# Which picks of an expert lookup are weighted on TensorE, and a last tile stored in two parts

### What does this kernel compute?

```python
eidx = jnp.take_along_axis(cidx, fpos, axis=-1)
g = jax.nn.softmax(fv, axis=-1)
u = u_tab[eidx]
act = jax.nn.gelu(jnp.einsum('td,thkd->thk', xb, u).astype(jnp.float32), approximate=False)
return jnp.einsum('thk,thkd->td', (g * act).astype(xb.dtype), v_tab[eidx])
...
x = x + g2 * peer(h2, peer_w_query[l], peer_sub_keys[l], peer_u[l], peer_v[l])
return rmsnorm_2(x, final_g)
```

### What was edited?

After the 36th pick, five of eight picks (instead of four) are weighted on TensorE, and so are picks 33 and 35; the very last pick, 511, goes to VectorE. The last tile's final scaling is done in two halves of 512 columns, each stored by its own DMA.

```diff
 def on_pe(n):
-    return n >= EARLY and n % 2 == 1
+    return (n in (EARLY - 3, EARLY - 1) or n >= EARLY and n % 8 in (1, 3, 4, 6, 7)) and n < NPICK - 1
...
-            for t in range(T):
+            for t in range(T - 1):
                 sp.wait_ge(fin_ok, t + 1)
                 sp.dma_start(out[t * P:(t + 1) * P, :], acc[t % 2]).then_inc(stored, 16)
-            sp.wait_ge(stored, 16 * T)
+            for half in range(2):
+                cols = slice(half * D // 2, (half + 1) * D // 2)
+                sp.wait_ge(fin_ok, T + half)
+                sp.dma_start(out[(T - 1) * P:T * P, cols], acc[(T - 1) % 2][:, cols]).then_inc(stored, 16)
+            sp.wait_ge(stored, 16 * (T + 1))
...
-                    dve.scalar_tensor_tensor(out=a, in0=a, scalar=ssf[:, 2:3], in1=fgrow, op0=ALU.mult, op1=ALU.mult)\
-                       .then_inc(fin_ok, 1)
+                    for cols in (slice(0, D),) if t < T - 1 else (slice(0, D // 2), slice(D // 2, D)):
+                        dve.scalar_tensor_tensor(out=a[:, cols], in0=a[:, cols], scalar=ssf[:, 2:3], in1=fgrow[:, cols],
+                                                 op0=ALU.mult, op1=ALU.mult).then_inc(fin_ok, 1)
```

### Where does the old version spend its time?

One profiled execution on the slowest core, in us unless ns is written; L12 is line 12 of the kernel. 1 busy time (PEld: TensorE's weight loads), 2 busy tenths in 40 slices (PEclk: granted clock), 3 DMA queues, 4 the chain that ended last, 5 costly groups with the idle time before them and its releaser, 6 DMA issues.

```text
span 2753.0 us, 20245 instructions
## 1 busy us (share of the span) xinstructions
PE 2146.2 (78%) x6216; PEld 996.3 (36%) x6216; DVE 1735.2 (63%) x3703; ACT 770.9 (28%) x2121; POOL 614.3 (22%) x540
## 2 busy tenths in 40 slices
PE   5999999999999999999899555556565566555555
PEld 3454555444444444454478212122121222112211
DVE  6344455211124305125579999999999999989987
ACT  2022364010000002222333333343333333333332
POOL 0000000000000000000024444444444444444443
PEclk9999999999999999999999677767776777766676
DMA  9521011211236421201159999999999999999997
GB/s 372 214 112 62 31 62 40 83 61 61 91 149 258 173 78 75 87 36 62 46 227 368 409 426 414 413 408 414 421 420 387 409 420 423 418 389 414 425 412 321
DMA packets 85495, 694.57 MB, mean 252 GB/s; under 512 B 9488, under 2 KB 9488, under 8 KB 10512
## 3 DMA queue, kind: packets, MB, share of 16 engines
q0 software_dynamic: 77184, 587.24, 52.1%
q1 hardware_dynamic: 7200, 98.57, 9.4%
q10 hardware_dynamic: 1008, 7.54, 0.7%
HBM read 691.21 MB, written 2.10 MB: 252 GB/s over the span
## 4 chain that ended last, share of the span: by engine, by line
PE 46%; DMA 23%; DVE 21%; issue 6%; POOL 2%; ACT 1%; POOLq 0%; DVEq 0%; ACTq 0%
PE PS L472 21%; DMA arena<-in_peer_uv,arena 17%; PE PS L502 8%; DVE arena L1820 7%; DMA ring<-in_peer_uv,arena 4%; PE PS L1007 4%; DVE arena L1808 3%; PE PS L1053 3%; DVE ring L1808 3%; POOL arena L1893 2%; PE PS L657 2%; PE PS L677 1%; PE PS L666 1%; PE PS L1028 1%; DVE arena L429 1%
## 5 line engine op out<-in xcount | busy, mean ns | idle before, releaser
L1346 PE MATMUL PS<-ring,arena 128*128 128x512 f32 x472 | 376.9, 945 | 361.6 <-ACT arena L1507 330.7
L1893 POOL DMA_INDIRECT arena<-in_peer_uv,arena x276 | 331.2, 1200 | 829.8 <-DVE arena L1790 479.5
L1346 PE MATMUL PS<-arena 128*128 128x512 f32 x480 | 319.6, 807 | 160.3 <-ACT arena L1507 159.9
L472 PE MATMUL PS<-arena,ring 128*128 128x512 f32 x832 | 364.6, 597 | 4.2 <-ACTq L318 2.4
L1808 DVE CUSTOM_DVE_ANT_0 arena<-arena 128x1024 f32<-128x1024 f32 x276 | 334.9, 1228 | 47.5 <-DMA arena<-in_peer_uv,arena 46.5
L1893 POOL DMA_INDIRECT ring<-in_peer_uv,arena x236 | 269.9, 1144 | 370.9 <-DVE arena L1820 277.7
L1346 PEld LDWEIGHTS PS<-ring,arena 128*128 128x128 f32 x472 | 121.7, 284 | 598.0 <-ACT arena L1507 492.7
L1500 ACT ACTIVATE arena<-arena 128x1 f32<-128x1 f32 x512 | 103.7, 203 | 820.1 <-DVE arena L1808 819.6
L1808 DVE CUSTOM_DVE_ANT_0 ring<-ring,arena 128x1024 f32<-128x1024 f32 x236 | 283.4, 1223 | 58.0 <-DMA ring<-in_peer_uv,arena 54.5
L472 PE MATMUL PS<-hT,ring 128*128 128x256 f32 (+1 forms) x944 | 308.3, 488 | 6.3 <-ACT hT L349 3.6
L1346 PEld LDWEIGHTS PS<-arena 128*128 128x128 f32 x480 | 114.4, 255 | 365.9 <-ACT arena L1507 250.9
(11 more groups left out here) (296 smaller groups left out, 2351.8 us busy)
## 6 DMA issues: line engine op xcount, KB each, us to landing
ring<-in_wstream SPq DMA_DIRECT2D x46, 2048.0 KB, 7.6
arena<-in_ada POOLq DMA_DIRECT2D x24, 2048.0 KB, 8.8
arena<-in_peer_uv,arena POOLq DMA_INDIRECT x276, 8.1
ring<-in_peer_uv,arena POOLq DMA_INDIRECT x236
xT<-in_xT ACTq DMA_DIRECT2D x1, 2048.0 KB, 14.3
arena<-in_alibi ACTq DMA_DIRECT2D x1, 2048.0 KB, 11.7
result<-arena SPq DMA_DIRECT2D x4, 512.0 KB, 8.6
arena<-in_subkeys ACTq DMA_DIRECT2D x1, 1024.0 KB, 4.9
```

The source lines that it names most:

```text
L472: ins = pe.matmul(o, l, r, start=(a == 0), stop=(a == len(lhs) - 1))
L1346: ins = pe.matmul(bank(6 + b), diag[:, k % NDIAG, :], rows[slot_of(n)][:, D + b * 512:D + (b + 1) * 512], start=opens, stop=closes)
L1893: pool.indirect_dma_start(rows[j], None, ap["peer_uv"], bass.IndirectOffsetOnAxis(ap=eidx[:, t, e:e + 1], axis=0)).then_inc(landed[j], 16)
```

### How fast was the old version?

| | before |
|---|---|
| median of 3 runs | 2750.32 us (2749.73 to 2753.46) |
| the profiled execution | 2754.86 us, span 2753.0 us |
| TensorE busy | 2146.2 us (78%) |
| VectorE busy | 1735.2 us (63%) |
| ScalarE busy | 770.9 us (28%) |
| indirect gathers | 587.24 MB in their queue (with other software transfers), 52.1% of 16 engines' span |
| longest part of the chain that ended last | TensorE 46%, DMA 23%, VectorE 21% |

### Faster or slower?

Change in run time: -0.48%.

The changed kernel takes 2738.56 us (median of 6 runs, 2736.97 to 2741.62) beside 2750.89 us for the kernel before on the same chip. The ratio is 0.9952, with a 95% interval of 0.9942 to 0.9962: 10 to 16 us, or about half a per cent, faster. The profiled execution of the changed kernel took 2738.54 us, its span 2736.7 us.

What follows compares the result with a forecast made beforehand. The prediction took saturated DMA transfers and a nearly full VectorE to share the limit in the gather stage. From 2750 us it took 15 us for the changes of tile and 3 us for the end: 2732 us, range 2715 to 2747 us.

Steps and rivals of the forecast that it cites:

- Most of the relief becomes idle time: Gather stage: of 78 us of VectorE work taken away, most lies beside saturated transfers and wins no time.
- The changes of tile give the gain: Gather stage, three changes of token tile: VectorE lags there; with stage start and end, 30 us at most, 15 us likely.
- the weaker start of the stage: Start of the gather stage: counted within the 30 us that could be won at most, without its own size.
- the 3 x 7 us of the forecast: Three changes of tile: a 200 us stretch with one needs 78 x 0.09 = 7 us more than an undisturbed one.
- The floor of 2.47 us a pick: Gather stage, undisturbed 2200 to 2400 us: 81 picks at 421 GB/s; no pick can fall below 2.47 us.
- TensorE still waits at each change for the previous tile's sum: Changes of tile: TensorE waits until VectorE has taken the previous sum, so 15 us is likely rather than 30 us.
- The end gives 3 us: Kernel's end: VectorE's own last addition removes a 2.23 us wait; scaling and storing in halves saves about 0.5 us.
- The strongest way to lose: Gather stage: paired products queue on TensorE, ScalarE waits, weights are held up; 2% of the stage, 2775 us; slower 0.08.
- its price of 3.8 us a product: TensorE in the gather stage: four matmuls of 949 ns per product; five in eight picks take 19.0 of 19.8 us.

### Why was the prediction right, and where its sizes were off?

The forecast was 2732 us, faster, in a range of 2715 to 2747 us; 2738.56 us were measured. The direction and the main mechanism held; the size did not: about 18 us of gain were forecast and 12 us measured, so a third of it did not come.

The main cause of the outcome is that VectorE, which could not keep up with the transfers around the changes of token tile, has 65 us less to do. The kernel before with VectorE's addition of one pick in eight cut to 8 columns, TensorE's work untouched, became 7.4 us faster (5 to 10 by its interval); the changed kernel with as much VectorE work put back, TensorE's five of eight picks kept, lost all but 3.0 us (0 to 6) of its gain.

- *Most of the relief becomes idle time, since the transfers are saturated inside the tiles.* Right. Between the changes of tile, 387 picks took 966.1 us before and 964.7 us after. With a further 180 us of VectorE work cut out of the changed kernel, all picks took 1311.3 instead of 1312.1 us. The Trainium skill's "DMA: Bandwidth & Descriptors" (section Bandwidth) gives 425 GB/s as the highest rate it measured for loads from HBM on a single core; the trace agrees, with 426 GB/s in the best slices and 418 to 421 GB/s sustained.
- *The changes of tile give the gain: with the weaker start of the stage and its end 30 us as the most, 15 us as likely.* The place was right: the three changes of tile hold 10.7 of the 13.5 us that the picks gained in the profile. The term was mis-sized: the choice of picks alone, with the end as before, measured 10.2 us (7 to 14). The step that failed is what the 30 us counted beside the changes. At 2.50 us a pick the three changes lost 22 us before (242.3 us for 88 picks), close to the 3 x 7 us of the forecast, and half of that was won. The start and the end of the stage gave nothing: picks 0 to 48 took 147.3 us before and 149.0 after, picks 408 to 511 took 255.8 and 255.6. The floor of 2.47 us a pick, from 81 gathers issued in 200 us, was a little low too. A count of 81 in a window can be off by one at its edges; the 421 GB/s of the same window make it 2.49 us, and over the 387 picks inside the tiles it was 2.50 us before, 2.49 after, and 2.50 with VectorE all but free of additions.
- *TensorE still waits at each change for the previous tile's sum.* Right: that wait went from 30.6 us in all to 25.5 us, and the dip at the change of tile is as deep as it was (367 GB/s); the kernel only comes out of it sooner.
- *The end gives 3 us: 2.2 by the last pick's own addition, 0.5 by the two stores.* The sum was met in the trace, from the start of the last dot product to the end 13.68 for 16.34 us, and the part after the start of the scaling shrank by 0.45 us. The attribution was wrong. VectorE's wait for the last product was so long because that product took 3.65 us, near the clock's lower level. With the new choice of picks and the old end it took 1.98 us, and the end was 1.7 us shorter with no change to its code; the last pick's own addition and the two stores add the other 1.0 us. With every second pick on TensorE as before and the end alone changed, VectorE has three additions (4.06 us) after the last dot product, and the kernel took 2752.47 us, no faster.
- *The strongest way to lose: products queue on TensorE and hold up the weights.* It didn't happen, and its price of 3.8 us a product, 19.0 us in a cycle of 19.8, was too high from the start: 3.78 us is a product at the clock's lower level throughout. The 949 ns are the mean length of one matmul, and matmuls overlap: on four of the eight buffers 372 of them kept TensorE busy for 298.2 us, 3.2 us for the four of a product, and on the other four buffers 372 for 246.9 us, 2.7 us a product. That makes about 14.7 us of the cycle. After the change it was less, about 12.5 us (946 matmuls in 590.2 us), as TensorE got busier and its granted clock rose. Some queuing came: GpSimd's waits for TensorE's products grew from 49 to 77 us, the lines below against 48.4 and 0.6 us before, without slowing the gathers.

The waits of the changed kernel from 1420 to 2735 us (engine and line, what was waited for, us in total, times, longest):

```profile
DVE arena L1812 <- DMA arena<-in_peer_uv,arena: 89.9, 96, 2.4
DVE ring L1812 <- DMA ring<-in_peer_uv,arena: 57.5, 54, 2.2
POOL arena L1898 <- PE PS L1350: 46.0, 42, 2.2
...
POOL ring L1898 <- PE PS L1350: 31.4, 30, 4.1
PE PS L1350 <- DVE arena L1833: 25.5, 3, 8.8
```

What stays open: relief of VectorE alone gave 7.4 us and the choice of picks 10.2 us. The intervals overlap, so the 3 us between them may be noise, or the faster last product (1.7 us in the trace), or the earlier release of buffers by TensorE. The two early picks on TensorE were not tried alone; in the profile the 1.4 us won by pick 36 are gone by pick 48.

### What carries over to other kernels?

Where a saturated transfer and a nearly full engine share the limit, an engine's relief is worth only what that engine loses in its worst stretches; find them (here the changes of tile, 10.7 of 13.5 us) and take the pace between them, over many items, as the floor. An end is a chain of few instructions that depends on the order of the work ahead of it: count what is left on each engine after the last arrival, for each order, and price TensorE's last product at either level of its clock (here 1.98 and 3.65 us), before adding the parts up.

### What did the runs show of the hardware?

TensorE's extra picks were nearly free. From 1700 to 2650 us it did 946 matmuls on the gathered rows instead of 744, 27% more, in 590.2 instead of 545.1 us, 8% more (260.9 + 329.3 against 298.2 + 246.9). The second term of each sum, the matmuls on the four buffers that gained picks, stands in these lines, before and after:

```profile
L1346 PE MATMUL PS<-arena 128*128 128x512 f32 x372 | 246.9, 805 | 109.7 <-ACT arena L1507 109.4
L1350 PE MATMUL PS<-arena 128*128 128x512 f32 x570 | 329.3, 728 | 109.4 <-ACT arena L1511 109.4
```

In the 1280 us of the gathers it was busy for 817.93 us instead of 769.52, and the granted clock rose from 0.74 to 0.82, a mean of stretches at 1.2 and at 2.4 GHz: four matmuls of one pick take 1.98 us in some places of the timeline before and 3.78 us in others. The Trainium skill's "TensorE: Matmul & The Clock Gate" (Part 1) says that the throttled state is the default and activity lifts it; both traces agree. The pace of the gathers didn't follow: with TensorE's work and clock (0.75) as before and VectorE relieved, as many gathers passed as in the changed kernel (501 and 500). Where TensorE ends the chain the clock does count: the last pick's product took 3.65 us before and 1.98 us with the new choice of picks.
